# Order of the opening casts and copies in a hybrid decoder layer

**Trace summary.** One profiled execution on the slowest core, in us unless ns is written; L12 is line 12 of the kernel. 1 busy time (PEld: TensorE's weight loads), 2 busy tenths in 40 slices (PEclk: granted clock), 3 DMA queues, 4 the chain that ended last, 5 costly groups with the idle time before them and its releaser, 6 DMA issues.

```text
span 344.6 us, 5613 instructions; the slowest of 8 cores (340.5 to 344.6 us)
## 1 busy us (share of the span) xinstructions
PE 320.4 (93%) x2178; PEld 253.6 (74%) x2178; DVE 219.4 (64%) x431; ACT 174.6 (51%) x323; POOL 13.0 (4%) x20
## 2 busy tenths in 40 slices
PE   0599999999999899988999999999999999999992
PEld 0498886899999778766766766657787777778870
DVE  1889652548233395742664357988967777777675
ACT  1566364442223474654154156579755656555560
POOL 0060000000401100000000000000000000000000
PEclk9999999999999999999999899999999999999997
DMA  6999500794495714433195999999978999999001
GB/s 183 222 328 363 190 3 0 237 305 192 117 301 196 247 61 141 154 122 125 29 309 189 284 327 327 325 330 280 325 304 264 330 329 348 344 346 359 2 1 37
DMA packets 12375, 76.49 MB, mean 222 GB/s; under 512 B 1810, under 2 KB 2450, under 8 KB 3901
## 3 DMA queue, kind: packets, MB, share of 16 engines
q1 hardware_dynamic: 11335, 71.08, 62.9%
q0 software_dynamic: 720, 4.72, 4.2%
q10 hardware_dynamic: 294, 0.33, 0.5%
HBM read 75.34 MB, written 0.79 MB: 221 GB/s over the span
## 4 chain that ended last, share of the span: by engine, by line
PE 88%; DVE 5%; DMA 3%; ACT 2%; issue 1%; SPq 0%; DVEq 0%; ACTq 0%
PE PS L1524 14%; PE PS L1970 11%; PE PS L2014 8%; PE PS L1613 7%; PE PS L1542 4%; PE PS L1790 4%; PE PS L1794 4%; PE PS L1791 4%; DMA sb<-w_c 3%; PE PS L1990 3%; PE PS L1765 3%; PE PS L1995 3%; PE PS L1986 3%; PE PS L1706 2%; PE PS L1878 2%; PE PS L1752 2%
## 5 line engine op out<-in xcount | busy, mean ns | idle before, releaser
L1524 PE MATMUL PS<-sb,sb 128*128 128x266 f32 (+3 forms) x312 | 48.4, 314 | 0.0
L1524 PEld LDWEIGHTS PS<-sb,sb 128*128 128x128 f32 x312 | 43.9, 189 | 4.1 <-issue 1.0
L1970 PEld LDWEIGHTS PS<-sb,sb 128*128 128x128 f32 x352 | 42.6, 192 | 3.3 <-issue 0.4
L1970 PE MATMUL PS<-sb,sb 128*128 128x112 f32 (+1 forms) x352 | 42.6, 274 | 0.3 <-ACT sb L973 0.3
L1234 DVE TENSOR_TENSOR sb<-sb,sb 128x1024 fp32r<-128x1024 f32 x32 | 38.1, 1216 | 3.8 <-ACT sb L841 3.7
L841 ACT ACTIVATE sb<-sb 128x1024 fp32r<-128x1024 f32 x32 | 33.0, 1053 | 8.2 <-DMA sb<-w_all 5.0
L1436 DVE TENSOR_TENSOR sb<-sb,sb 128x1024 fp32r<-128x1024 f32 x22 | 26.9, 1224 | 16.0 <-ACT sb L998 16.0
L998 ACT ACTIVATE sb<-sb 128x1024 fp32r<-128x1024 f32 x22 | 23.2, 1055 | 25.2 <-PE PS L2014 25.2
L2014 PE MATMUL PS<-sb,sb 128*67 128x512 f32 x132 | 34.2, 395 | 0.5 <-DVE sb L1429 0.5
L1384 DVE TENSOR_TENSOR sb<-sb,sb 128x1024 fp32r<-128x1024 f32 x22 | 26.6, 1222 | 4.4 <-ACT sb L962 4.3
L1790 PE MATMUL PS<-sb,sb 128*67 128x512 f32 x64 | 27.0, 422 | 0.0
(11 more groups left out here) (253 smaller groups left out, 485.6 us busy)
## 6 DMA issues: line engine op xcount, KB each, us to landing
sb<-w_all SPq DMA_DIRECT2D x50, 1024.0 KB, 12.6
sb<-w_own SPq DMA_DIRECT2D x10, 1024.0 KB, 15.4
sb<-x_rows SPq DMA_DIRECT2D x4, 512.0 KB, 10.9
sb<-consts SPq DMA_DIRECT2D x1, 1959.0 KB, 30.0
sb<-w_c SPq DMA_DIRECT2D x2, 576.0 KB, 11.9
sb<-w_ukv SPq DMA_DIRECT2D x1, 1024.0 KB, 30.7
sb<-state SPq DMA_DIRECT2D x1, 256.0 KB, 5.7
state_s_out<-sb SPq DMA_DIRECT2D x1, 256.0 KB, 5.5
```

The source lines that it names most:

```text
L1524: i = T.matmul(out, x, w, start=k == 0 and n == 0, stop=k == KT - 1 and n == 2)
L1970: i = T.matmul(bank(f % 2, n), block_of(f, k), X2W[:, NO * k:NO * k + n], start=nth == 0, stop=nth == KT - 1)
```

**Starting point.**

| what | value |
|---|---|
| time, median of 3 runs | 345.5 us (345.0 to 345.9) |
| the profiled execution | 346.44 us, span 344.6 us on its slowest core, core 5 |
| spans of the other cores | 340.5 to 342.5 us |
| busy share on core 5: TensorE, VectorE, ScalarE, GpSimd | 93%, 64%, 51%, 4% |
| the chain that ended last: TensorE, VectorE, DMA, ScalarE | 88%, 5%, 3%, 2% |
| VectorE's four copies of the first turned tile | 1.36 us, from 13.23 us |
| TensorE's 24 products of the third tile's latent | 3.35 us (0.14 us each), from 32.72 us |
| VectorE's latents of the first tile | 1.26 us, from 24.21 us |

**Reference program.**

```python
xp = layer_norm(jnp.concatenate([meta, x_prompt], axis=1), ln0_g, ln0_b)
...
def mixer_inputs(xn, pos, w_in, q_norm_g, kv_norm_g, w_uq):
    h = xn @ w_in
    q_lat, c_raw, kr_raw, rq, rk, rv, rg, ga, gb = jnp.split(h, np.cumsum(IN_SIZES)[:-1].tolist(), axis=-1)
    ...
    c = rms_norm(c_raw, kv_norm_g)
    k_rope = rope(kr_raw[:, :, None, :], pos)[:, :, 0]
    ...
    rv = rv.reshape(b, t, RET_HEADS, RET_DV)
```

**Change tried.** On ScalarE the first tile's copies come ahead of the cast of the first latent weight part, the cast of v0 ahead of the third tile's square root, and the cast of v1 ahead of the first tile's latent squares. On VectorE the first tile's copies come ahead of the second tile's normalisation, and the low part of v0 ahead of the first tile's latents. The low part of v1 moves from VectorE to GpSimd. On TensorE the turn of the third tile stands after two of the three groups of products of the second tile's latent (before: after one).

```diff
@@ -644,6 +644,8 @@
                                         ).then_inc(pool_done, at(pool_done, f"x low {t}"))
                 if t == 0:
                     nc.gpsimd.tensor_copy(XO[:], XF[0][:, :, 0:NW]).then_inc(pool_done, at(pool_done, "own x"))
+            pool.wait_ge(act_done, after(act_done, "v1 high"))
+            nc.gpsimd.tensor_tensor(VL1[:], slab("v1")[:], VH1[:].bitcast(F32), ALU.subtract).then_inc(pool_done, at(pool_done, "v1 low"))
             pool.wait_ge(pe_done, after(pe_done, f"x turned {NT - 1}"))
             nc.gpsimd.memset(LASTQ[:], 0.0).then_inc(pool_done, at(pool_done, "quarters cleared"))
             pool.wait_ge(pe_done, after(pe_done, "used k1"))
@@ -741,17 +743,17 @@
                 act.wait_ge(s_wc[j], 16)
                 A.activation(WCH[:, 4 * j:4 * j + 4, :], WC[:, 4 * j:4 * j + 4, :], ACT.Copy).then_inc(act_done, at(act_done, f"wc high {j}"))
 
-            wc_high(0)
             act.wait_ge(s_vecs, 16)
             x_first(0)
+            wc_high(0)
             x_high(0)
             wc_high(1)
             x_first(1)
             x_high(1)
+            high("v0", V_PARTS[0])
             x_deviation(2)
+            high("v1", V_PARTS[1])
             latent_squares(0)
-            high("v0", V_PARTS[0])
-            high("v1", V_PARTS[1])
             for t in range(2, NT):
                 x_first(t)
                 x_high(t)
@@ -1105,22 +1107,20 @@
             x_stats(0)
             x_norm(0)
             x_stats(1)
-            x_norm(1)
             dve.wait_ge(s_ident, 16)
             dve.wait_ge(s_vecs, 16)
             x_evac(0)
+            x_norm(1)
             wc_low(0)
             x_evac(1)
             wc_low(1)
             x_stats(2)
             x_norm(2)
+            low("v0", V_PARTS[0])
             dve.wait_ge(s_kvg, 16)
             latents(0)
             for t in range(2, NT):
                 x_evac(t)
-                if t == 2:
-                    low("v0", V_PARTS[0])
-                    low("v1", V_PARTS[1])
                 x_low(t)
                 if t > 2:
                     latents(t - 2)
@@ -1532,7 +1532,7 @@
 
                 wait(f"a:x high {t}")
                 for n, (xp, wp) in enumerate(((0, 0), (1, 0), (0, 1)) if low_last == "w" else ((0, 0), (0, 1), (1, 0))):
-                    if n == 1 and between:
+                    if n == 2 and between:
                         between()
                     if xp:
                         wait(f"{'dp'[t < 2]}:x low {t}")
@@ -1555,7 +1555,7 @@
 
             def first_values():
                 take((v_bank(0),), "a:v 0")
-                done(by_part(bank(v_bank(0), 512), 0, value_weights, (("a:v0 high", "a:v1 high"), ("d:v0 low", "d:v1 low")), "w"), "values 0")
+                done(by_part(bank(v_bank(0), 512), 0, value_weights, (("a:v0 high", "a:v1 high"), ("d:v0 low", "p:v1 low")), "w"), "values 0")
 
             def latent(t):
                 wait(f"a:x high {t}")
```

**Outcome.** The kernel now needs 1.3% more time.

The changed kernel takes 350.4 us (median of 4 runs, 349.2 to 351.0) against 345.7 us for the kernel before in the same comparison: a ratio of 1.0133, 95% interval 1.0112 to 1.0154, so 4.7 us slower. The profiled execution took 350.45 us, with a span of 348.6 us on its slowest core, again core 5.

What follows compares the result with a forecast made beforehand. It took TensorE as the bound, with 88% of the span. A first latent 0.3 us earlier was swallowed by the third tile's wait, the sum 0.4 to 0.7 us slower: 346.1 us, range 344.7 to 347.4.

Steps and rivals of the forecast that it cites:

- The earlier start of the first latent: TensorE's opening: with the second tile's turn ending near 16.5 us, the first latent starts some 0.3 us earlier than 16.80.
- The late turn of the third tile: Square root behind v0's cast on ScalarE: slab lands about 22.4 us, turn can start at 25.6 instead of 24.17.
- the prediction's sum: Whole kernel: the earlier start is swallowed by the third tile's wait, leaving it 0.4 to 0.7 us slower.
- The sum on VectorE: From 25.6 us, the work up to the third tile's low part comes to 32.9 to 33.4 us instead of 32.42.
- GpSimd's low part should be done before it is needed: Second value slab's low part, moved to GpSimd: expected ready before its use, with no time given for it.

**Why the prediction was wrong.**

The main cause: the low part of the second value slab, moved to GpSimd, held up a VectorE instruction of 0.29 us for 2.8 us. This instruction, the addition that finishes the first tile's rope columns from two inputs in SBUF, took 3.08 us on core 5 and ended 0.15 us after GpSimd's. Behind it in VectorE's order stood the third tile's copies, for which ScalarE's cast, the third tile's low part and TensorE's third latent waited. With that one part put back on VectorE and all else left as changed, the ratio to the kernel before was 1.0035 [1.0008, 1.0061], on a chip of lower clock, instead of 1.0133 [1.0112, 1.0154]; with that one part alone moved in the kernel before it was 1.0063 [1.0035, 1.0090]. Behind the hold came a second loss: TensorE's clock fell while it waited.

- **The earlier start of the first latent, predicted as 0.3 us: right on core 5 only.** On that core, whose rows the prediction read, it was 6.72 us from the first turn to the first latent before (10.08 to 16.80) and 6.36 after (9.17 to 15.53). In the mean of the eight cores it was 5.82 us before and 6.09 after, and on five cores the first latent came 0.4 to 0.9 us later: the second tile's turn, whose normalisation now stands behind the first tile's copies, started 4.4 to 4.7 us after the first turn instead of 2.7 to 3.3.
- **The late turn of the third tile, predicted to start 3.2 us after the first value slab lands: right, but it set nothing.** On core 5 the slab landed at 21.5 us and the turn started at 24.70; on five other cores the distance was 3.2 us as well. With the square root put ahead of the cast the turn came at 22.73 us in the mean of the cores instead of 24.06, and the third latent at 35.09 instead of 34.87: no gain. The third latent hung on another path, from the second slab's cast over GpSimd's low part and what it held. That the kernel became slower at all, as the prediction's sum had it, was luck: the loss came of a cause that it didn't have.
- **The sum on VectorE: the step that failed.** It gave the first tile's latents 1.3 us, and nothing to GpSimd's instruction beside them. They took 4.06 us (27.56 to 31.62), 2.8 of it the hold. Over the eight cores the instruction that was held took 3.40 us in the mean, a hold of 3.1. Without the 2.8 us for which TensorE then stood idle, the third latent on core 5 would have started at 35.53 - 2.8 = 32.7 us, as before, and in the mean at 32.06 instead of 34.87 (31.45 before); that is an estimate from these rows.
- **"GpSimd's low part should be done before it is needed": the wrong question, and not quite so.** GpSimd ended at 31.47 us on core 5, and TensorE's weight load for the last first values had waited 0.45 us for it. Above all the step asked when GpSimd's result is ready, and not what GpSimd's instruction does to VectorE while it runs. Rows of the kernel before held the answer.

The timeline of the kernel before, core 5 (start, duration, engine, line, operation):

```profile
12.50 0.81 DVE L1053 TENSOR_SCALAR sb<-sb,sb 128x1024 f32<-128x1024 f32 x1
...
14.50 1.35 DVE L1097 TENSOR_TENSOR sb<-sb,sb 128x1152 fp32r<-128x1152 f32 x1
...
16.84 2.20 POOL L643 TENSOR_TENSOR sb<-sb,sb 128x1024 fp32r<-128x1024 f32 x1 [16.39 <-ACT sb L708]
...
17.84 2.42 DVE L1097 TENSOR_TENSOR sb<-sb,sb 128x1152 fp32r<-128x1152 f32 x1 [0.71 <-ACT sb L742]
...
21.01 2.18 POOL L643 TENSOR_TENSOR sb<-sb,sb 128x1024 fp32r<-128x1024 f32 x1
...
22.25 1.50 DVE L1053 TENSOR_SCALAR sb<-sb,sb 128x1024 f32<-128x1024 f32 x1
...
25.18 0.29 DVE L1091 TENSOR_TENSOR sb<-sb,sb 128x128 f32<-128x128 f32 x1
```

The low part of a latent weight half took 1.35 us with GpSimd still and 2.42 us when it started under a GpSimd subtraction: it ended 1.22 us after that one's end at 19.04, and on all eight cores the distance was 1.2 us, whenever it had begun. The normalisation of a tile, 0.81 us alone, took 1.50: it started at 22.25 under a GpSimd subtraction that ended at 23.19, and ended 0.56 us behind it. That fits a wait inside the recorded duration, and not a slower run. The last row is the instruction of the main cause undisturbed, 0.29 us.

The Trainium skill, "SBUF — State Buffer", section "Who interferes with whom", says that a VectorE instruction with two SBUF inputs contends with a GpSimd instruction that reads SBUF, over a shared port pair that is an exclusive lock, so that the order of issue decides which of them is blocked. The traces agree, in both directions: 3.08 us against 0.29 for VectorE, and, with GpSimd's low part alone moved in the kernel before, 5.66 us against 4.6 for GpSimd when it came second.

- **TensorE's clock: not in the prediction.** The prediction assumed that TensorE goes on at full pace after any wait. After 2.8 us with nothing to do the granted clock stood at 0.50 in the third latent on six of eight cores, which took 4.8 to 6.0 us; on the two that kept the clock it took 3.4. On core 5 the hold's 2.8 us and the clock's 2.67 (6.02 - 3.35) make 5.5 us, the whole delay of the fourth tile's turn there (35.91 to 41.39).

In the mean of the cores the third latent starts 3.4 us later and takes 1.3 us longer, and the spans grow by 4.6 us. What the clock costs in the third latent arrives whole at the end. From the start of the third latent to the end of the span it is 310.4 to 310.6 us on seven cores of the kernel before (311.9 on core 5, whose clock stood at 0.50 at 194 to 196 us), and 310.5 and 310.6 on the two cores of the changed kernel that kept the clock; it is 311.9 to 312.1 on the five whose third latent took 4.8 to 4.95 us, and 313.1 on core 5 with its 6.02. With ten extra products in the idle time ahead of the third latent no core lost the clock there, and it is 310.4 to 310.7 on all eight.

That kernel wasn't faster all the same (ratio 1.0141): on five cores the clock had fallen at the turn already, and there the extra products stood in the way. Fewer of them, in both idle times, didn't keep the clock (1.0148). So no run shows the time of the changed kernel with the hold and at full clock. What makes up the 0.35% that is left without GpSimd's part was not taken apart; the late turn can have a part in it, since in that kernel, on two cores, TensorE waited 1.8 and 3.0 us for the turn and for nothing from there to the third latent.

**What to carry to other kernels.**

Before work goes to GpSimd, look at which VectorE instructions will start while it runs: here those with two inputs in SBUF, and a tile's normalisation, waited until the GpSimd instruction ended, however short they were themselves, and all that was queued behind them waited too. In a trace such a wait doesn't show as idle time but as a duration: compare the longest and the shortest of one group of equal shape. And a long idle time on TensorE should be priced twice, once for itself and once for a possible lower clock behind it.

**What the runs showed of the hardware that was not expected.**

- Cutting GpSimd's subtraction into eight pieces all but ended the hold (0.29 to 0.77 us for the instruction that had taken 3.08) but made GpSimd's work longer, 6.7 to 8.2 us from the first to the last piece instead of 4.6, as VectorE's two-input instructions went in between.
- Not every VectorE instruction was held. Under GpSimd's 4.61 us subtraction a reciprocal of one SBUF column took 0.16 us and a product of PSUM with SBUF 0.18, as in the kernel before.
- After idle times of 2.8 us on all eight cores of one execution the clock fell on six and stayed on two; in another execution it fell on five cores at the earlier wait instead (1.9 to 3.2 us), and was back for the third latent there. The Trainium skill, "TensorE: Matmul & The Clock Gate", section "What's actually happening", has two levels, 1.2 GHz by default and 2.4 GHz under activity; the granted 0.50 and 1.00, with third latents of 0.25 and 0.14 us per product, agree.
